# Merge-gate projections moved from the last stage to between the attention tiles, through DRAM as f32

### What is the reference?

```python
h = rmsnorm(x)
a_u, a_v, a_gate, b_qkv, b_gate, g_a, g_b = split(h @ w_in)     # 1024 -> 10240 columns
ya = sgu(gelu(a_u), layernorm(gelu(a_v))) * silu(a_gate)        # branch A
yb = dilated_attention_mixture(b_qkv) * silu(b_gate)            # branch B, 3 dilations
merged = sigmoid(g_a) * (ya @ w_oa) + sigmoid(g_b) * (yb @ w_ob)
out = x + merged @ w_out
```

### Which lines change?

The 64 gate tiles (16 blocks of 128 columns, 4 groups of 512 tokens) become parts of their own, called `fill`. From the third attention step on, each task of a step adds 0.4 of a fill to a credit, and a fill is done when the credit reaches one; further ones stand at the end of each head pair. VectorE and ScalarE take turns to copy a tile from PSUM to one of two f32 buffers, and the sync queue stores it to an internal DRAM tensor. In the merge, a pair of gate tiles is read back into one of four buffers, and ScalarE takes tanh of both in one instruction of 1024 columns. The weight slots are fixed by kind during attention (two each for q, k and v, two for the fills, and a ninth for the branch B gate), and the branch B gate uses one ring of buffers for tanh and product.

```diff
+FILL_EARLY, FILL, FILL_TURN = 0.0, 0.40, 1.0
...
+    def dense(self, col):
+        self.n_dense += 1
+        return self.load("w_in", col, 6 + self.n_dense % 2)
...
+    def fill(self, share):
+        self.credit += share
+        while self.credit >= 1 and self.fills < 64:
+            self.credit -= 1
+            k = self.fills
+            self.fills += 1
+            if k % 4 == 0:
+                self.fill_w = self.dense(COL_GA + k // 4 * 128)
+            part = Part("fill", i=k, p=k // 4, g=k % 4)
+            self.uses(part, (self.fill_w,), "gp_mm", k + 1)
+            self.bank(part)
+            self.parts.append(part)
+            self.release(part.banks[0], "gp_act" if k % 2 else "gp_dve", k // 2 + 1)
...
     for i, task in enumerate(now):
             task()
             if qi < len(nq):
                 nq[qi]()
                 qi += 1
+            o.fill(FILL)
...
             for g in range(4):
                 o.gate(hp, g)()
+            o.fill(FILL_TURN)
             o.flush(tag="att")
+            o.fill(FILL_TURN if hp < 3 else 64)
...
-            mix_loads[j] = (o.load("w_in", COL_GA + j * 128), o.load("w_in", COL_GB + j * 128),
-                            o.load("w_oa", j * 128), o.load("w_ob", j * 128, rows=4))
+            mix_loads[j] = (o.in_turn("w_oa", j * 128), o.in_turn("w_ob", j * 128, rows=4))
...
+        self.gates = nc.dram_tensor("gates", [2, 8, 4, 128, 512], F32, kind="Internal").ap()
...
+            elif part.kind == "fill":                      # sync queue
+                q.wait_ge(S["gp_act" if i % 2 else "gp_dve"], i // 2 + 1)
+                nc.sync.dma_start(out=self.gates[part.p // 8, part.p % 8, part.g], in_=self.gs[i % 2][:]).then_inc(
+                    self.g_out[i % 2], 16)
+            elif part.kind == "c1":
+                for n in range(2):
+                    q.wait_ge(self.g_out[n], 16 * 32)
+                q.wait_ge(S["ya_ok"], 32)
+                if i >= 4:
+                    q.wait_ge(S["m1_ok"], i - 3)
+                    q.wait_ge(S["mm_ok"], i - 3)
+                nc.sync.dma_start(out=self.gl[i % 4][:], in_=self.gates[:, part.p, part.g].rearrange("w p c -> p w c")).then_inc(
+                    self.g_back[i % 4], 16)
...
-                for n, (src, rows) in enumerate(((self.hTo, 8), (self.hTo, 8), (self.yaT, 8), (self.ybT, 4))):
+                for n, (src, rows) in enumerate(((self.yaT, 8), (self.ybT, 4))):      # tensor queue, merge
...
+            elif kind == "fill" and i % 2 == 1:            # scalar queue
+                q.wait_ge(S["gp_mm"], i + 1)
+                if i >= 2:
+                    q.wait_ge(self.g_out[1], 16 * (i // 2))
+                sc.activation(self.gs[1][:], self.bank[part.banks[0][0]][:], AF.Copy).then_inc(S["gp_act"], 1)
...
-                sc.activation(self.ta[i % 2][:], self.bank[part.banks[0][0]][:], AF.Tanh, scale=0.5).then_inc(S["ta_ok"], 1)
-                sc.activation(self.tb[i % 2][:], self.bank[part.banks[1][0]][:], AF.Tanh, scale=0.5).then_inc(S["tb_ok"], 1)
+                sc.activation(self.gl[i % 4][:], self.gl[i % 4][:], AF.Tanh, scale=0.5).then_inc(S["th_ok"], 1)
...
+            elif kind == "fill" and i % 2 == 0:            # vector queue
+                q.wait_ge(S["gp_mm"], i + 1)
+                if i >= 2:
+                    q.wait_ge(self.g_out[0], 16 * (i // 2))
+                ve.tensor_copy(self.gs[0][:], self.bank[part.banks[0][0]][:]).then_inc(S["gp_dve"], 1)
```

More of the change, by code:

```diff
@@ L30 @@
 NSQ, NLR, NE = 4, 3, 4
-NTG, NSG, NTY = 2, 4, 2
+NSG, NTY = 4, 2
 NVG, NVN, NSA = 8, 6, 3
+FILL_EARLY, FILL, FILL_TURN = 0.0, 0.40, 1.0
 def ssl(start, n, step):
@@ L87, in __init__ @@
         self.lag_qk = 1
+        self.turn = -1
+        self.n_dense = 0
+        self.fills = 0
+        self.credit = 0.0
     def number(self, kind):
@@ L119, in flush, with load, in_turn @@
         self.pend = keep
-    def load(self, source, col, rows=8):
+    def load(self, source, col, slot, rows=8):
         k = len(self.loads)
-        self.loads.append((source, col, rows))
+        mine = [i for i, at in enumerate(self.loads) if at[0] == slot]
+        self.loads.append((slot, len(mine) + 1))
         self.let_go.append(None)
-        self.parts.append(Part("w_load", i=k, source=source, col=col, rows=rows, slot=k % NW))
+        self.parts.append(Part("w_load", i=k, source=source, col=col, rows=rows, slot=slot, after=mine[-1] if mine else -1))
         return k
+    def in_turn(self, source, col, rows=8):
+        self.turn += 1
+        return self.load(source, col, self.turn % NW, rows)
+    def dense(self, col):
+        self.n_dense += 1
+        return self.load("w_in", col, 6 + self.n_dense % 2)
     def uses(self, part, loads, sem, value):
@@ L131, in uses, with weights_of @@
             self.let_go[k] = (sem, value)
-    def weights_of(self, hp, p):
-        if (hp, p) not in self.step_w:
+    def weights_of(self, s, q_and_k=True, v=True):
+        if s < 12:
+            hp, p = s // 3, s % 3
             c = COL_QKV + p * 1536 + hp * 128
-            self.step_w[hp, p] = (self.load("w_in", c), self.load("w_in", c + 512), self.load("w_in", c + 1024))
-        return self.step_w[hp, p]
+            have = self.step_w.setdefault((hp, p), [None, None, None])
+            for n in ((0, 1) if q_and_k else ()) + ((2,) if v else ()):
+                if have[n] is None:
+                    have[n] = self.load("w_in", c + 512 * n, 2 * n + s % 2)
     def gate_weights(self, hp):
         if hp not in self.fin_w:
-            self.fin_w[hp] = self.load("w_in", COL_BG + hp * 128)
+            self.fin_w[hp] = self.load("w_in", COL_BG + hp * 128, NW)
         return self.fin_w[hp]
@@ L231, in step @@
         s = hp * 3 + p
-        if p == 2:
-            self.gate_weights(hp)
         d = PATTERNS[p][1]
         nbo = NCH // d
-        self.weights_of(hp, p)
-        if s + 1 < 12 and prefetch:
-            self.weights_of((s + 1) // 3, (s + 1) % 3)
+        self.weights_of(s)
+        if prefetch:
+            self.weights_of(s + 1, v=s < 3)
         for g in range(4):
@@ L326, in first @@
             part = Part("c1", i=n, p=j, g=g)
-            self.uses(part, loads, "c1_mm", 4 * n + 4)
-            for _ in range(4):
+            self.uses(part, loads, "c1_mm", 2 * n + 2)
+            for _ in range(2):
                 self.bank(part)
@@ L331, in first @@
             box["ps"] = part.banks
-            self.release(part.banks[0], "ta_ok", n + 1)
-            self.release(part.banks[1], "tb_ok", n + 1)
         def second():
@@ L337, in second @@
             self.parts.append(Part("c2", i=n, p=j, g=g, banks=list(box["ps"])))
-            self.release(box["ps"][2], "m1_ok", n + 1)
-            self.release(box["ps"][3], "mm_ok", n + 1)
+            self.release(box["ps"][0], "m1_ok", n + 1)
+            self.release(box["ps"][1], "mm_ok", n + 1)
         self.submit(first, second, lag=1)
@@ L367, in order_of_work @@
         task()
-    o.weights_of(0, 1)
+    o.weights_of(1)
     pend_halo = [13, 12]
@@ L371, in order_of_work @@
         task()
+        o.fill(FILL_EARLY)
         if i % 4 == 3 and pend_halo:
@@ L392, in order_of_work @@
         hp, p = n // 3, n % 3
+        if p == 2:
+            o.gate_weights(hp)
         nq, after = o.step((n + 1) // 3, (n + 1) % 3, lag=5 if n + 2 < 12 else 3) if n + 1 < 12 else ([], [])
@@ L406, in order_of_work @@
             pend_fin.pop(0)()
+        o.weights_of(n + 2, q_and_k=False)
         if n == 9:
@@ L425, in ug_load @@
         if j < 8 and j not in ug_loads:
-            ug_loads[j] = (o.load("w_in", COL_U + j * 128), o.load("w_in", COL_G + j * 128))
+            ug_loads[j] = (o.in_turn("w_in", COL_U + j * 128), o.in_turn("w_in", COL_G + j * 128))
     def a0(part):
@@ L550 @@
     "va_set", "v_mm", "v_ok", "sc_mm", "ex_ok", "mk_ok", "pv_mm", "acc_ok",
-    "bg_mm", "tg_ok", "sg_ok", "ty_ln", "ty_ex", "ty_mul", "yb_ok",
+    "bg_mm", "tg_ok", "gp_mm", "gp_act", "gp_dve", "sg_ok", "ty_ln", "ty_ex", "ty_mul", "yb_ok",
     "wm_ok", "wt_mm", "wt_ok", "rowsum_mm", "cst_ok",
@@ L554 @@
     "ug_mm", "gu_ok", "t2_ok", "sa_ok", "gm_ok", "m2_ok", "ya_ok",
-    "c1_mm", "ta_ok", "tb_ok", "m1_ok", "mm_ok", "mt_ok", "fo_mm", "ot_ok",
+    "c1_mm", "th_ok", "m1_ok", "mm_ok", "mt_ok", "fo_mm", "ot_ok",
 )
@@ L578, in __init__ @@
             self.sem[name] = self.semaphore(name)
-        self.w_in = [self.semaphore(f"w_in{i}") for i in range(NW)]
+        self.w_in = [self.semaphore(f"w_in{i}") for i in range(NW + 1)]
         self.x_in = [self.semaphore(f"x_in{i}") for i in range(NXT + 2)]
         self.xf_in = [self.semaphore(f"xf_in{i}") for i in range(3)]
+        self.g_out = [self.semaphore(f"g_out{i}") for i in range(2)]
+        self.g_back = [self.semaphore(f"g_back{i}") for i in range(4)]
         self.stored = [self.semaphore(f"stored{i}") for i in range(3)]
@@ L621, in place @@
         acc_a, off = m.at("acc", [128, 2, T], F32, off)
```

(59 more changed lines are left out.)

### What does the profiler show before the change?

The page is one execution under the profiler, slowest core; times in us unless marked ns, Lnnn a source line. Parts: engine busy times, 40 slices in busy tenths (PEclk is TensorE's granted clock), DMA queues, the critical chain, the costliest instruction groups (busy, mean ns, idle before and its releaser), DMA issues.

```text
span 1064.9 us, 20423 instructions; the slowest of 8 cores (1053.9 to 1064.9 us)
## 1 busy us (share of the span) xinstructions
PE 952.2 (89%) x7264; PEld 538.6 (51%) x7264; DVE 602.6 (57%) x894; ACT 526.9 (49%) x946; POOL 162.2 (15%) x161
## 2 busy tenths in 40 slices
PE   2658779998899988999889979899999999999998
PEld 1326364674566745666456834444444444444343
DVE  6736795566676666766667866766553222222243
ACT  5645876658676586765867465643332121221100
POOL 2000000010000100000010000025454333342100
PEclk9779989999899998999989989999999999999999
DMA  9943531122312223112047100004465833342197
GB/s 244 213 102 60 100 90 10 12 21 22 30 14 20 23 19 31 16 16 25 9 56 80 21 17 1 1 2 40 39 56 64 85 35 35 35 43 28 65 294 274
DMA packets 101616, 62.52 MB, mean 59 GB/s; under 512 B 88720, under 2 KB 92816, under 8 KB 101520
## 3 DMA queue, kind: packets, MB, share of 16 engines
q0 software_dynamic: 91728, 26.61, 26.9%
q1 hardware_dynamic: 7344, 25.71, 7.1%
q10 hardware_dynamic: 2448, 8.91, 2.9%
HBM read 79.44 MB, written 8.39 MB: 82 GB/s over the span
## 4 chain that ended last, share of the span: by engine, by line
PE 70%; ACT 10%; DVE 8%; issue 6%; DMA 5%; ACTq 0%; POOL 0%; DVEq 0%; POOLq 0%; SPq 0%
PE pb L889 16%; PE pb L782 13%; PE pb L801 12%; PE pb L875 10%; PE pb L897 5%; DMA wr<-w_in 4%; PE pb L856 4%; ACT lr L934 3%; PE pb L828 3%; PE pb L836 3%; PE pb L813 2%; ACT lr L937 1%; DVE hb L1018 1%; DMA xt<-xh 1%; DVE kT L1034 1%
## 5 line engine op out<-in xcount | busy, mean ns | idle before, releaser
L782 PE MATMUL pb<-hTo,wr 128*128 128x512 bf16 x768 | 190.5, 394 | 12.0 <-DVE hTo L1024 9.1
L730 POOL DMA_DIRECT2D wr<-w_in x72 | 63.8, 896 | 523.2 <-PE pb L801 337.8
L927 ACT ACTIVATE sq<-pb 128x512 bf16<-128x512 f32 (+1 forms) x120 | 69.9, 585 | 121.2 <-PE pb L782 120.6
L943 ACT ACTIVATE E<-pb 128x512 bf16<-128x512 f32 x192 | 102.7, 589 | 37.2 <-PE pb L813 37.0
L782 PEld LDWEIGHTS pb<-hTo,wr 128*128 128x128 bf16 x768 | 73.2, 101 | 94.3 <-issue 24.5
L801 PE MATMUL pb<-wr,hTo 128*128 128x128 bf16 x1536 | 114.4, 229 | 2.6 <-DVE acc L1070 2.4
L889 PE MATMUL pb<-hTo,wr 128*128 128x512 bf16 x512 | 115.8, 379 | 0.5 <-DMA wr<-w_in 0.5
L875 PE MATMUL pb<-hTo,wr 128*128 128x512 bf16 x512 | 112.4, 382 | 0.0
L801 PEld LDWEIGHTS pb<-wr,hTo 128*128 128x128 bf16 x1536 | 103.7, 123 | 8.8 <-issue 5.8
L1154 DVE SCALAR_TENSOR_TENSOR m<-ta,pb 128x512 f32<-128x512 f32 x32 | 22.0, 688 | 143.3 <-PE pb L889 125.4
L1034 DVE SCALAR_TENSOR_TENSOR kT<-pb,cf,lr 128x512 bf16<-128x512 f32 (+1 forms) x72 | 70.8, 983 | 55.1 <-ACT lr L937 54.9
(11 more groups left out here) (83 smaller groups left out, 1325.1 us busy)
## 6 DMA issues: line engine op xcount, KB each, us to landing
wr<-w_in POOLq DMA_DIRECT2D x72, 256.0 KB, 7.5
xt<-xh SPq DMA_DIRECT2D x16, 512.0 KB, 4.0
xf<-xo ACTq DMA_DIRECT2D x16, 512.0 KB, 5.9
out<-ot SPq DMA_DIRECT2D x16, 512.0 KB, 5.5
xt<-xo SPq DMA_DIRECT2D x12, 512.0 KB, 9.4
xtx<-xo SPq DMA_DIRECT2D x4, 512.0 KB, 12.3
Wv<-w_in POOLq DMA_DIRECT2D x2, 1024.0 KB, 15.0
wr<-w_oa POOLq DMA_DIRECT2D x8, 256.0 KB, 9.2
```

The costliest lines, as they stand in the source:

```text
L730: gp.dma_start(out=self.wr[part.slot][:, 0:part.rows, :], in_=w3(part.source, part.col, 128)).then_inc(self.w_in[part.slot], 16)
L782: ins = tn.matmul(ps[:, 0:part.n], w[:, kc, :], src[:, kc, part.t0:part.t0 + part.n], start=(kc == 0), stop=(kc == 7))
L927: sc.activation(self.sq[i % NSQ][:, 0:part.n], self.bank[part.banks[0][0]][:, 0:part.n], AF.Square).then_inc(S["sq_ok"], 1)
L943: sc.activation(self.E[i % NE][:, h].rearrange("p b c q -> p (b c q)"), self.bank[part.banks[h][0]][:], AF.Exp, scale=8.0).then_inc(S["ex_ ...
```

### How fast was the old version?

| | |
|---|---|
| time, median of 3 runs | 1065.46 us (1064.57 to 1125.9) |
| the profiled execution's own time | 1066.88 us |
| its span on the slowest core | 1064.9 us (cores: 1053.9 to 1064.9) |
| TensorE matmuls busy | 952.2 us (89%) |
| VectorE busy | 602.6 us (57%) |
| ScalarE busy | 526.9 us (49%) |
| GpSimd busy | 162.2 us (15%) |
| DMA | 62.52 MB, mean 59 GB/s |

### What did the forecast say?

It took TensorE to bound the kernel in both attention and the last stage. From 1065.5 us it subtracted 26 (idle time covered) and 6 (clock), added 5 (merge DMA) and 1 (late fill weights): 1039 us, range 1020 to 1064.

### Faster or slower?

Slower: a run takes 1.8% more time than it did.

The changed kernel takes 1084.04 us (median of four executions, 1076.31 to 1089.33) against 1065.06 us before: a ratio of 1.0177 (95% interval 1.0149 to 1.0205). It is slower by 1.8%. In some executions, of either kernel, the cores of one die show a lower granted clock and take longer; the times of the experiments and all ratios leave those executions out.

A forecast was written before the change was run, and what follows sets the result against it.

The forecast's parts named there:

- The 110.7 us of gate matmuls leave the last stage: Last stage (merge): 512 gate matmuls move into attention, between 160 and 640 us, leaving 384 matmuls, 83 us; not saved.
- just saturated: Merge: DMA work of 84 us against 83 us of TensorE; prefetch and four banks' depth hide some, so 5 us charged.
- The read-back had been put at 49 us: Merge: reading back 16.8 MB of gates at 340 GB/s takes 49 us of all DMA engines.
- The weights had been put at 35 us: Merge: the other loads took 0.39 of 194 us, 76 us; without the gate weights about 35 us remain.
- Late fill weights cost 1 us: Attention: weights for the fills that arrive late were charged with 1 us.
- The fills cover two thirds of 40.6 us of idle time: Attention, 160 to 640 us: about 56 spread fills cover 26 us of TensorE's idle time and win 6 us of clock.
- The strongest way to the other side: Merge: gates return too slowly, stage stays some 115 us, not 83; fills cover little over half the idle time; 1070 us.

### Why was the prediction wrong?

It forecast 1039 us; the kernel took 1084 us, against 1065 us before. The main cause is DMA: transfers that TensorE has to wait for in both stages that the change touches. With the fill weights issued one group earlier, the merge weights ahead of w_out, and no read-back of the gates, the kernel took 1046.9 us. The read-back then adds 20 us (1066.9), w_out ahead of the merge weights 5 us more (1071.6), and the late fill weights 12 us more (1084.0). The parts overlap, so another order of taking them away would share the sum of 37 us out otherwise.

- *The 110.7 us of gate matmuls leave the last stage and are done in attention; TensorE bounds both.* Right for attention. The merge took 85.6 us, 110.5 less than before, only without the DMA waits; with the read-back, and the order put right, it took 103 us with the DMA engines 0.99 busy: the transfers bound it.
- *DMA demand in the merge is 84 us against 83 us of TensorE: "just saturated", charged with 5 us.* This is the step that failed most. The DMA engines were 0.89 busy in 110 us, so 98 us of work, 15 more than TensorE had. The read-back had been put at 49 us and took 55. The weights had been put at 35 us and took 43. For them the prediction had started from 76 us before the change, a share of 0.39 read in the last 172 us of that merge and used for 194; the share of the whole merge, with w_out's load at its start, is 0.45 of 197 us, 89 us. And a balance of totals says nothing of order: w_out, 4 MB that nobody needs before the merge ends, stood in front of the weights that are needed after 12 us. The term measured 24 us (109.7 against 85.6), not 5. Neither part is the whole: the merge fell by 7.2 us with the order put right, by 13.9 us without the read-back, and by 24.1 us with both and the fill weights early.
- *Late fill weights cost 1 us.* They cost 5.4 us on the median core (711.2 against 705.8) and 12 us on the kernel. The load was written down where it is used, and GpSimd's queue held it up behind a load that waited 53 us for the end of a step; five loads then left together. How late the last one lands differs from core to core, and the metric takes the slowest.
- *The fills cover two thirds of 40.6 us of idle time, 26 us, and win 6 us of clock.* With the weights on time the stretch from the first score matmul to the v projection grew by 95.8 us for 110.7 us of matmuls, so 15 us were hidden, not 32. Idle time on one core fell from 33.6 to 22.5 us, which is 11 us and not 26; some 4 us are left for the clock (an estimate, the difference of the two), whose granted value rose from 0.97 to 0.99. ScalarE and VectorE had room for the copies, as argued: leaving out all copies and stores changed TensorE's idle time in attention by less than 1 us. What failed is the cover. On that core TensorE's waits for the two tiles that VectorE makes for the chain, kT and acc, fell from 20.3 to 13.7 us, and did not go. A fixed 0.4 of a fill per task may seldom stand right before the wait it should fill; that is not shown, as no other placing was tried.
- Two small terms were not in the sum: gate matmuls used to fill the wait for the last branch A tile at the start of the merge, now 2.7 us of idle time; and the part ahead of the attention became 5 us shorter, a gain that the forecast had no reason for.
- *The strongest way to the other side* was a slow read-back with a merge of 115 us, ending at 1070 us. The merge came at 110 us; 1084 us needed the late fill weights too.

The sum with measured terms: 1065 - 15 (hidden in attention) - 5 (ahead of it) + 3 (start of the merge) + 24 (merge) + 12 (late fill weights) = 1084 us. It adds medians over the cores to one term of the slowest core, so that it closes to the microsecond is in part luck.

### What carries over to other kernels?

Moving matmuls from a stage where TensorE streams to one where it waits wins only the idle time that they really cover, here 15 of 111 us. It also shortens the stage that they leave, and with it the time in which that stage's transfers were hidden: go through its loads again, first by their total against the new length, read from the whole stage, and then by deadline. A load that is issued in the program order of its first use lands late when its queue can be blocked by another slot: issue it one group ahead. On a metric of the slowest core, a wait whose length varies from core to core can cost more than its median; here 12 us against 5.

### What did the runs show of the hardware?

A byte is not one price. In the merge of the changed kernel (the two queue rows of 911 to 1021 us) the read-back moved 16.78 MB in 55 us of all DMA engines, 306 GB/s, in packets of about 1.9 KB. The weights are cast from f32 to bf16 on the way; they took 43 us for 4.85 MB as they land, 114 GB/s, in packets of about 370 bytes (twice the bytes as they are read, 227 GB/s). Whether the cast or the packet size makes them slow, no run separates.

Loads issued from different queues slow each other. The list of DMA issues (KB each, median us from issue to landing), first of the changed kernel, then without the read-back:

```profile
wout<-w_out POOLq DMA_DIRECT2D x2, 1024.0 KB, 24.8
```

```profile
wout<-w_out POOLq DMA_DIRECT2D x2, 1024.0 KB, 12.8
```

The median landing time of a w_out load was 24.8 us in the changed kernel and 12.8 us without the read-back, although the read-back is issued from the sync queue and w_out from GpSimd's; with the weights ahead of w_out and the fill weights early it was 46.1 us with the read-back and 18.5 us without. The Trainium skill, in "DMA: Bandwidth & Descriptors" under "Issuing engines are not separate DMA queues", says that transfers started by different engines run on the same 16 DMA engines and interleave; the traces agree.

After its 19.65 us wait in the merge TensorE took 3.57 us for eight matmuls of 512 columns, and the same after a wait of 3.71 us in attention; in the tiles ahead of the wait eight took 1.89 us:

```profile
942.60 3.57 PE L945 MATMUL pb<-yaT,wr 128*128 128x512 bf16 x8 [19.65 <-DMA wr<-w_oa]
```

The granted clock of these 3.3 us is 0.50. That is the lower of the two levels, 1.2 and 2.4 GHz. The whole tile of twelve matmuls took 5.07 us instead of 2.59, so the low clock adds some 2.5 us to this wait. The Trainium skill, in "TensorE: Matmul & The Clock Gate" under "What's actually happening", knows these two levels and no other; nothing in these traces speaks against it.
